# A recurrent core on one Trainium2 core: own products in quarters, norm product and block mask at other places, output products added in PSUM

## The chip, the cores and the metric

The kernel runs on one core of a Trainium2 chip as one launch. The time is that of the device in microseconds (us), the median of several executions; lower is better. The engines are TensorE (PE: matrix products into PSUM; PEld is its loading of stationary operands), VectorE (DVE), ScalarE (ACT) and GpSimd (POOL), each with an instruction queue of its own; SyncE (SP) issues most transfers. They wait for one another on semaphores. PSUM has eight banks of 512 fp32 columns on 128 partitions, and a product either overwrites or adds there.

## The reference, cut to what matters

One inference step of a two-layer backbone on 128 context and 256 latent tokens of width 1024: layer 0 mixes with gated linear attention and windowed attention, layer 1 with bidirectional RWKV-7, and each is followed by a mixture of 16 experts. All of it is fp32. The change lies in the recurrence of layer 1, which has 16 heads of 64 and two directions:

```python
def rwkv_scan(r, w, k, v, kk, a, s0):
    def step(s, inp):
        r_t, w_t, k_t, v_t, kk_t, a_t = inp
        sa = jnp.einsum('bhvk,bhk->bhv', s, -kk_t)
        s = s * w_t[:, :, None, :] + sa[..., None] * (kk_t * a_t)[:, :, None, :] + v_t[..., None] * k_t[:, :, None, :]
        return s, jnp.einsum('bhvk,bhk->bhv', s, r_t)
...
    o_f, s_f, k_f = direction(0, False, s_f0)
    o_b, s_b, k_b = direction(1, True, s_b0)
    o = o_f + o_b
```

## The kernel before, in words

The recurrence is computed by chunks of 64 tokens: 6 chunks (2 of context, 4 of latent tokens) in each of 2 directions, so 12 units. The heads go in pairs, one on partitions 0 to 63 and one on 64 to 127, and the loop over the `KC` = 8 pairs is written out engine by engine, each engine's program in its own block. There is no scheduler: the order of the code is the order of the queue.

A turn for pair `c` has two parts. `inverse_pe`, `inverse_dve` and `inverse_act` invert a triangular matrix per unit in five levels: a left product, a mask on VectorE, a right product, a subtraction. Between these stand products of the next pair's preparation and of the last pair's normalisation. Then `steps_pe`, `steps_dve` and `steps_act` go through four steps (`s` = 0 to 3). Steps 0 and 1 treat four lanes (context and latent, forward and backward), steps 2 and 3 the two latent lanes; `FIRST` and `lanes_at` say which. For both heads, a step on TensorE is:

- L2918: the state's part of the right-hand side (bank 3). VectorE copies it (L2736, `RH`).
- L2923: the state's part of the output, into columns 256 on of bank 7 (`SOLVED_BANK`). ScalarE copies it to `OS` (L2613).
- L2930: the inverse times the right-hand side, the solved rows (bank 7). VectorE (L2749) and ScalarE (L2610) store a half each into `ZV`.
- L2946: the change of the state (bank 3, steps 0 to 2). VectorE adds it to the state (L2762), which ScalarE has decayed before (`decays_act`, L2593).
- L2952: the rest of the output, from the solved rows, into the first columns of bank 7. VectorE adds it to `OS` (L2766), which raises `s_os`.

In the waits of these steps stands work for the pairs to come. `own_pe` (L2796) makes the 12 units' matrices of the next pair in banks 0 to 2 (`MATS`), six units behind the outputs of step 0 and six behind the solved rows of step 1. `norm_pe` (L2293) adds squares over a head, from ScalarE's `inputs_act` (L2209, L2210); ScalarE's `root_act` takes it up. `left_pe` (L2822) is the first level's left product of the next pair, for direction 0 behind the solved rows of step 3 into bank 4, for direction 1 at the end into bank 5; this second one is called the closing product below, as it ends the steps. VectorE masks the blocks of `MATS` that these need (`blocks_dve`, L2663), once per direction, and sums and transposes them (L2675 to L2683). `s_ma` counts own and crossed products, three a turn. GpSimd prepares operands, and adds both directions' outputs (`sum_pool`) after the last `s_os`.

## Time and profile before

| | |
|---|---|
| median of three runs | 1512.42 us (1508.44 to 1515.20) |
| the profiled execution | 1510.55 us |
| its span on the core | 1508.8 us |
| TensorE busy | 1397.9 us (93%) |
| VectorE busy | 555.5 us (37%) |
| ScalarE busy | 515.2 us (34%) |
| GpSimd busy | 332.2 us (22%) |
| mean granted clock of TensorE | 0.983 |

The span goes from the first to the last instruction of the profiled execution; the time of that execution is 1.75 us longer. Busy time of TensorE is modelled from pipelined products, so the time from one group's start to the next group's start says better what a group takes than its own duration does. A granted clock of 1.00 is 2.4 GHz. The recurrent core lies between 768 and 1108 us.

### The profile page before, as it was taken

Reading aid. Unit: us, or ns where it says so; the run is one execution under the profiler, and the core shown is the slowest. Engines: PE = TensorE matmul, PEld = TensorE weight load, DVE = VectorE, ACT = ScalarE, POOL = GpSimd, SP = SyncE. Lnnn points to the kernel's source line nnn. Section 1 sums busy time; section 2 is a strip of 40 time slices with the busy share of each in tenths; the row PEclk is TensorE's granted clock in tenths of the full one; section 3 lists DMA queues with packets and bytes.
Section 4 is the critical chain, followed back from the end, with each engine's and each line's share of the span. In section 5 each row is a group of like instructions: output and inputs, shape, how many; then the busy total and the mean of one; then the engine's idle time right before and its main releaser. Section 6 shows DMA issues by size and latency. Waiting matters only on the chain. (4 is left out here: it accounts for less than half of the span.)

```text
span 1508.8 us, 41386 instructions
## 1 busy us (share of the span) xinstructions
PE 1397.9 (93%) x17800; PEld 891.5 (59%) x17800; DVE 555.5 (37%) x1405; ACT 515.2 (34%) x1162; POOL 332.2 (22%) x360
## 2 busy tenths in 40 slices
PE   6999999989999998999989888998989899999996
PEld 3655765645555554555567777777755655555553
DVE  2053222622111114713146666667624411211126
ACT  3254331322111111311356676776422211211112
POOL 0045200100000001300255776766310200000012
PEclk9999999999999999999999999999999999999998
DMA  9637552999999998332100000000035799999991
GB/s 392 270 119 287 213 207 88 377 366 389 379 373 368 381 377 353 141 140 102 38 4 6 7 6 5 7 5 6 7 142 208 293 364 372 375 366 379 377 398 53
DMA packets 54613, 329.63 MB, mean 218 GB/s; under 512 B 6742, under 2 KB 10326, under 8 KB 19288
## 3 DMA queue, kind: packets, MB, share of 16 engines
q1 hardware_dynamic: 45008, 294.77, 50.4%
q0 software_dynamic: 5248, 19.01, 3.3%
q10 hardware_dynamic: 4232, 14.04, 2.4%
q8 instruction: 97, 1.59, 0.4%
q14 instruction: 28, 0.23, 0.0%
HBM read 305.62 MB, written 22.16 MB: 217 GB/s over the span
## 5 line engine op out<-in xcount | busy, mean ns | idle before, releaser
L1679 PE MATMUL ps<-ring,arena 128*64 128x256 f32 x2048 | 242.2, 384 | 6.0 <-ACT arena L1794 4.9
L1679 PEld LDWEIGHTS ps<-ring,arena 128*64 128x64 f32 x2048 | 141.8, 137 | 96.2 <-issue 35.1
L1689 PE MATMUL ps<-ring,arena 128*32 128x128 f32 x4096 | 131.8, 275 | 0.0
L1883 DVE TENSOR_TENSOR arena<-arena,ps 64x256 f32<-64x256 f32 (+1 forms) x128 | 40.6, 358 | 246.0 <-ACT arena L1800 246.0
L1715 PE MATMUL ps<-ring,arena 128*64 128x512 f32 x512 | 129.8, 605 | 0.0
L1799 ACT ACTIVATE arena<-ps 64x256 f32<-64x256 f32 x64 | 24.2, 378 | 307.1 <-PE ps L1679 307.1
L1933 POOL DMA_INDIRECT arena<-moe_rows,arena x12 | 11.4, 953 | 521.3 <-DMA moe_rows<-arena 518.3
L1689 PEld LDWEIGHTS ps<-ring,arena 128*32 128x32 f32 x4096 | 106.0, 110 | 25.9 <-issue 24.6
L1807 ACT ACTIVATE arena<-ps 32x256 f32<-32x256 f32 x128 | 47.9, 374 | 160.3 <-PE ps L1715 159.2
L1898 DVE COPY arena<-ps 64x512 f32<-64x512 f32 x64 | 44.0, 688 | 108.9 <-PE ps L1715 108.2
L1721 PE MATMUL ps<-ring,arena 128*32 128x256 f32 x1024 | 71.3, 388 | 0.0
L2822 PE MATMUL ps<-ring 64*64 64x64 f32 x1536 | 59.3, 224 | 10.4 <-ACT arena L2532 5.7
L1721 PEld LDWEIGHTS ps<-ring,arena 128*32 128x32 f32 x1024 | 23.4, 108 | 68.9 <-issue 51.9
L2822 PEld LDWEIGHTS ps<-ring 64*64 64x64 f32 x1536 | 51.3, 137 | 21.8 <-issue 11.1
L1886 DVE COPY arena<-ps 128x192 f32<-128x192 f32 x64 | 22.9, 358 | 100.8 <-PE ps L1706 100.8
L2454 ACT ACTIVATE arena<-ps 128x384 f32<-128x384 f32 x35 | 17.2, 491 | 115.5 <-PE ps L317 37.3
L2822 PE MATMUL ps<-ring,arena 64*64 64x64 f32 x1536 | 55.6, 221 | 0.4 <-DVE arena L2693 0.4
L2822 PEld LDWEIGHTS ps<-ring,arena 64*64 64x64 f32 x1536 | 49.3, 135 | 10.4 <-issue 5.4
L1715 PEld LDWEIGHTS ps<-ring,arena 128*64 128x64 f32 x512 | 31.6, 135 | 35.8 <-issue 29.9
L2344 DVE SCALAR_TENSOR_TENSOR arena<-arena,vecs,HT 128x384 f32<-128x384 f32 x48 | 26.2, 614 | 62.1 <-PE ps L317 37.0
L366 PE MATMUL ps<-ring,arena 128*32 128x256 f32 x512 | 34.2, 410 | 14.1 <-DMA ring<-wstream 12.8
L1924 POOL DMA_INDIRECT moe_tokens<-arena x12 | 11.7, 978 | 160.8 <-DVE arena L1612 157.7
(371 smaller groups left out, 2487.3 us busy)
## 6 DMA issues: line engine op xcount, KB each, us to landing
ring<-wstream SPq DMA_DIRECT2D x270, 1024.0 KB, 7.6
moe_rows<-arena ACTq DMA_DIRECT2D x28, 384.0 KB, 7.1
arena<-moe_tokens POOLq DMA_DIRECT2D x12, 512.0 KB, 6.6
arena<-wfirst SPq DMA_DIRECT2D x3, 1024.0 KB, 17.5
moe_rows<-arena ACTq DMA_DIRECT2D x4, 512.0 KB
XT<-xT SPq DMA_DIRECT2D x2, 768.0 KB, 5.3
consts<-cst SPq DMA_DIRECT2D x1, 1488.0 KB, 23.3
yT<-HT SPq DMA_DIRECT2D x3, 384.0 KB, 3.2
```

The lines of the kernel that those rows point to most:

```text
L366: mm = pe.matmul(bank(ADA_BANK, 256)[32 * g:32 * g + 32], SC[:, k, :], w[:, a, g, :], start=k == 0, stop=k == KC - 1)
L1679: mm = pe.matmul(bank(h, 256)[HD * x:HD * x + HD], TOKE[:, k, 0:MANY], w[:, kk, x, :], start=k == 0, stop=k == KC - 1)
L1689: mm = pe.matmul(bank(2 + h, P)[FEW * x:FEW * x + FEW], TOKE[:, k, MANY:CAP], w[:, kk, x // 2, x % 2 * P:x % 2 * P + P], start=k == 0, sto ...
L1715: mm = pe.matmul(bank(4, 512)[HD * x:HD * x + HD], HIDG[:, f, 0:MANY], w[:, f % 2, 512 * x:512 * x + 512], start=f == 0, stop=f == 3)
L1721: mm = pe.matmul(bank(5, 256)[FEW * x:FEW * x + FEW], HIDG[:, f, MANY:CAP], w[:, f % 2, 256 * x:256 * x + 256], start=f == 0, stop=f == 3)
L1799: act.activation(HIDR[HD:P, h, 0:256], bank(h, 256)[0:HD], ACT.Silu)
L1807: last = act.activation(ROWE[MANY:CAP, kept, 256 * x:256 * x + 256], bank(5, 256)[FEW * x:FEW * x + FEW], ACT.Copy)
L1883: hid = dve.tensor_tensor(x, x, bank(b, GU - 256 if b > 1 else 256)[HD:P], ALU.mult)
L1886: dve.tensor_copy(HIDG[:, 2 * h:2 * h + 2, :], ps[:, 3072:4096].rearrange("p (f s) -> p f s", f=2)[:, :, 0:CAP]).then_inc(s_tts, 1)
L1898: copy = dve.tensor_copy(ROWE[0:MANY, kept, 512 * x:512 * x + 512], bank(4, 512)[HD * x:HD * x + HD])
L2344: return dve.scalar_tensor_tensor(out=XM[x % 2][:, k, :], in0=XX[:, k, :], scalar=V[:, at:at + 1], in1=HT[:, k, :], op0=ALU.mult, op1=ALU.add)
L2822: mm = pe.matmul(bank(o, HD, HD * n)[h].rearrange("p (b j) -> p b j", b=2), dn(left)[h, d, n], right[h, d, n].unsqueeze(1).broadcast_to([H ...
```

## The change

- `own_pe` takes units in the order `OWN` and is called with three units at a time: behind the outputs of step 0, behind the solved rows of step 1, behind the outputs of step 1, behind the solved rows of step 2. It raises `s_ma` when a direction is complete, so that `s_ma` counts four a turn.
- `norm_pe` stands ahead of the solved rows of step 2 in place of behind them.
- `blocks_dve` for direction 1 stands in step 2, behind the storing of the solved rows, in place of the end of step 1.
- The output's two products go to a bank of their own (`OUT_BANK` = 5), the second adding to the first in PSUM. A product of one row of zeros (`ZERO`) with a row of constants opens the bank in each step, and the others add. ScalarE copies the sum to `OS` once, which raises `s_os`; VectorE's addition and its semaphores are gone. Bank 5 is also a bank of the inverse, so TensorE waits for `s_inv` ahead of step 0's zero product and for `s_os` ahead of the closing product.
- A memset of `ZERO` at the start of the block, and a wait of `steps_pe` for it.

```diff
@@ -2169,7 +2169,7 @@
         pool_o = Order(nc.gpsimd, s_pool)
         NINV, NLL = 2 * (NLEV + 1), 2 * NLEV
         LEFT_BANKS, RIGHT_BANKS, SIDE = (4, 5), (4, 5), 6
-        STATE_BANK, SOLVED_BANK = 3, 7
+        STATE_BANK, SOLVED_BANK, OUT_BANK = 3, 7, 5
         LORA_BANKS, FIRST_BANKS, FIRST_SIDE = (3, 7, 3, 7), (3, 4, 5, 6), 0
         MATS = ps[:, 0:2 * U2].rearrange("p (d n x i) -> p d n x i", d=2, n=NCH, x=2)
 
@@ -2608,9 +2609,10 @@
                     if s < 3:
                         act.wait_ge(s_zd, c * 3 + (s + 1))
                     act.activation(ZV[h, 0, x:x + w], lanes_of(SOLVED_BANK, w, h), ACT.Copy, scale=-1.0).then_inc(s_sw, 1)
-                    act.wait_ge(s_oz, c * 4 + (s + 1))
-                    act.wait_ge(s_sv, c * 4 + (s + 1))
-                    act.activation(OS[:, x:x + w], lanes_of(SOLVED_BANK, w, slice(0, P), 256), ACT.Copy).then_inc(s_ozc, 1)
+                    act.wait_ge(s_out, c * 4 + (s + 1))
+                    if s == 0 and c:
+                        act.wait_ge(s_osum, c)
+                    act.activation(OS[:, x:x + w], lanes_of(OUT_BANK, w, slice(0, P)), ACT.Copy).then_inc(s_os, 1)
                     if s == 1 and j is not None:
                         act.wait_ge(s_op, j)
                         inputs_act(act, j)
@@ -2658,8 +2660,7 @@
                                          op0=ALU.mult, op1=ALU.add).then_inc(s_cen, 1)
 
             def blocks_dve(dve, c, d):
-                if d == 0:
-                    dve.wait_ge(s_ma, c * 3 + 1)
+                dve.wait_ge(s_ma, c * 4 + 1 + d if c else 2)
                 block = dve.tensor_tensor(dn(AF)[:, d], MATS[:, d, :, 0, :],
                                           SBM[:, d].unsqueeze(1).broadcast_to([P, NCH, CH]), ALU.mult)
                 if d == 0:
@@ -2752,6 +2753,7 @@
                             blocks_dve(dve, nx, 0)
                         if s == 2:
                             first_level_dve(dve, 0)
+                            blocks_dve(dve, nx, 1)
                         if s == 3:
                             first_level_dve(dve, 1)
                             first_turn_dve(dve, 1)
@@ -2761,15 +2763,10 @@
                             for a, b, new in next_states(s, g):
                                 last = dve.tensor_tensor(new, new, lanes_of(STATE_BANK, w, halves[g])[:, a:b], ALU.add)
                         last.then_inc(s_zu, 1)
-                    dve.wait_ge(s_out, c * 4 + (s + 1))
-                    dve.wait_ge(s_ozc, c * 4 + (s + 1))
-                    dve_o(dve.tensor_tensor(OS[:, x:x + w], OS[:, x:x + w], lanes_of(SOLVED_BANK, w, slice(0, P)), ALU.add))
-                    dve.sem_inc(s_os, 1)
-                    if nx is not None and s == 1:
-                        blocks_dve(dve, nx, 1)
 
             @block.vector
             def _(dve):
+                dve.memset(ZERO, 0.0).then_inc(s_zero, 1)
                 dve_o.inc(dve.memset(DTF, 0.0))
                 for d in range(2):
                     blocks_dve(dve, 0, d)
@@ -2789,13 +2786,15 @@
                 pe.wait_ge(s_osq, b + 1)
                 pe.matmul(bank(SIDE), heads, OD[:, 1], start=True, stop=True).then_inc(s_var2, 1)
 
+            OWN = (0, 1, 2, 3, 4, 5, 8, 9, 10, 11, 6, 7)
+
             def own_pe(pe, c, y0, y1):
-                for y in range(y0, y1):
+                for y in OWN[y0:y1]:
                     d, n = chunks[y]
                     for g, h in enumerate(halves):
                         mm = pe.matmul(ps[h, y * P:y * P + P], KB[h, d, n, g], AR[h, d, n], start=True, stop=True)
-                if y1 == 2 * NCH:
-                    mm.then_inc(s_ma, 1)
+                    if y in (5, 7):
+                        mm.then_inc(s_ma, 1)
 
             def crossed_pe(pe, c, half):
                 for d, n in by_d[half]:
@@ -2904,6 +2903,8 @@
                 pe.matmul(bank(SIDE), heads, KKB, start=True, stop=True).then_inc(s_bo, 1)
 
             def steps_pe(pe, c, nx, j):
+                if c == 0:
+                    pe.wait_ge(s_zero, 1)
                 pe.wait_ge(s_si[c % 2], c // 2 * 32 + 32)
                 pe.wait_ge(s_zc, c + 1)
                 pe.wait_ge(s_cc, c + 1)
@@ -2919,24 +2920,27 @@
                     mm.then_inc(s_rh, 1)
                     if s:
                         pe.wait_ge(s_os, c * 4 + s)
+                    else:
+                        pe.wait_ge(s_inv, c * NINV + NINV)
+                    pe.matmul(bank(OUT_BANK, CH * len(lanes_at(s))), ZERO[0:1, :], C[0:1, 0:CH * len(lanes_at(s))],
+                              start=True, stop=False)
                     for g, h, x, a, d, n in ln:
-                        mm = pe.matmul(bank(SOLVED_BANK, CH, 256 + CH * a)[h], ZV[:, g, x], RM[:, g, d, n], start=True, stop=True)
-                    mm.then_inc(s_oz, 1)
+                        pe.matmul(bank(OUT_BANK, CH, CH * a)[h], ZV[:, g, x], RM[:, g, d, n], start=False, stop=False)
                     if s == 0:
                         pe.wait_ge(s_inv, c * NINV + NINV)
                         pe.wait_ge(s_dt, c + 1)
+                    if s == 2 and j is not None:
+                        pe.wait_ge(s_bon, c + 1)
+                        norm_pe(pe, j)
                     pe.wait_ge(s_rhs, c * 4 + (s + 1))
                     for g, h, x, a, d, n in ln:
                         mm = pe.matmul(bank(SOLVED_BANK, HD, HD * a)[h], dT[h, d, n], RH[h, a], start=True, stop=True)
                     mm.then_inc(s_so, 1)
                     if nx is not None:
-                        if s == 1:
-                            own_pe(pe, nx, NCH, 2 * NCH)
+                        if s in (1, 2):
+                            own_pe(pe, nx, NCH * s - NCH // 2, NCH * s)
                         if s == 3:
                             left_pe(pe, nx, 1, 0)
-                    if s == 2 and j is not None:
-                        pe.wait_ge(s_bon, c + 1)
-                        norm_pe(pe, j)
                     pe.wait_ge(s_sv, c * 4 + (s + 1))
                     pe.wait_ge(s_sw, c * 4 + (s + 1))
                     if s == 0:
@@ -2945,17 +2949,20 @@
                         for g, h, x, a, d, n in ln:
                             mm = pe.matmul(bank(STATE_BANK, HD, HD * a)[h], BK[:, g, d, n], ZV[:, g, x], start=True, stop=True)
                         mm.then_inc(s_st, 1)
-                    pe.wait_ge(s_ozc, c * 4 + (s + 1))
                     if s == 0:
                         pe.wait_ge(s_m1, c + 1)
                     for g, h, x, a, d, n in ln:
-                        mm = pe.matmul(bank(SOLVED_BANK, CH, CH * a)[h], ZV[h, g, x], m1[h, d, n], start=True, stop=True)
+                        mm = pe.matmul(bank(OUT_BANK, CH, CH * a)[h], ZV[h, g, x], m1[h, d, n], start=False,
+                                       stop=a == ln[-1][3])
                     mm.then_inc(s_out, 1)
                     if nx is not None:
                         if s == 0:
                             pe.wait_ge(s_op, nx + 1)
-                            own_pe(pe, nx, 0, NCH)
+                            own_pe(pe, nx, 0, NCH // 2)
+                        if s == 1:
+                            own_pe(pe, nx, NCH, NCH + NCH // 2)
                         if s == 3:
+                            pe.wait_ge(s_os, c * 4 + 4)
                             left_pe(pe, nx, 1, 1)
 
             @block.tensor
```

Where the change moves instructions (the line numbers are of each version's own). TensorE before, from the solved rows of step 1 to the state product of step 2:

```order
L2930 MATMUL ps<-ring 64x64 x8
L2796 MATMUL ps<-arena 64x128 x12
L2946 MATMUL ps<-ring,arena 64x64 x8
L2952 MATMUL ps<-ring 64x64 x8
L2918 MATMUL ps<-ring,arena 64x64 x4
L2923 MATMUL ps<-ring 64x64 x4
L2930 MATMUL ps<-ring 64x64 x4
L2293 MATMUL ps<-arena,consts 128x384
L2946 MATMUL ps<-ring,arena 64x64 x4
```

TensorE now, over the same stretch. L2937 is the solved rows, L2795 own products, L2950 the state product, L2955 and L2928 the parts of the output, L2919 the right-hand side, L2925 the zero product:

```order
L2937 MATMUL ps<-ring 64x64 x8
L2795 MATMUL ps<-arena 64x128 x6
L2950 MATMUL ps<-ring,arena 64x64 x8
L2955 MATMUL ps<-ring 64x64 x8
L2795 MATMUL ps<-arena 64x128 x6
L2919 MATMUL ps<-ring,arena 64x64 x4
L2925 MATMUL ps<-consts,arena 128x128
L2928 MATMUL ps<-ring 64x64 x4
L2293 MATMUL ps<-arena,consts 128x384
L2937 MATMUL ps<-ring 64x64 x4
L2795 MATMUL ps<-arena 64x128 x6
L2950 MATMUL ps<-ring,arena 64x64 x4
```

The own products stand there in three groups of 6 in place of one of 12, the norm product ahead of the solved rows, and the zero product between right-hand side and output.

VectorE before, from the last state addition of step 1 to that of step 2. L2766 is the output's addition, L2663 the block mask:

```order
L2762 TENSOR_TENSOR arena<-arena,ps 64x128
L2766 TENSOR_TENSOR arena<-arena,ps 128x256
L2663 TENSOR_TENSOR ring<-ps,arena 128x384
L2736 COPY ring<-ps 128x128
L2675 TENSOR_TENSOR ring<-ring 128x192
L2676 TENSOR_TENSOR ring<-ring,arena 128x192
L2749 TENSOR_SCALAR ring<-ps 64x128
L2680 TENSOR_TENSOR ring<-ring,consts 128x192
L2762 TENSOR_TENSOR ring<-ring,ps 64x128 x2
L2766 TENSOR_TENSOR arena<-arena,ps 128x128
```

VectorE now, over the same stretch. L2664 is the block mask, L2750 the storing of the solved rows, L2764 the state's addition:

```order
L2764 TENSOR_TENSOR arena<-arena,ps 64x128
L2737 COPY ring<-ps 128x128
L2676 TENSOR_TENSOR ring<-ring 128x192
L2677 TENSOR_TENSOR ring<-ring,arena 128x192
L2750 TENSOR_SCALAR ring<-ps 64x128
L2681 TENSOR_TENSOR ring<-ring,consts 128x192
L2664 TENSOR_TENSOR ring<-ps,arena 128x384
L2764 TENSOR_TENSOR ring<-ring,ps 64x128 x2
L2737 COPY ring<-ps 128x128
```

The output's additions are gone, and the block mask stands between the sums (L2681) and the state's addition of step 2.

## Rows read from the trace of the kernel before

**Rows 1.** Stretches: length, busy us (count) of PE, PEld, DVE, ACT, POOL; granted clock.

```profile
798.52:841.33 42.81, 38.28 (x850) 30.73 (x849) 28.45 (x68) 29.18 (x65) 25.41 (x26) 0.96 0.02 6
...
883.03:924.75 41.72, 37.03 (x850) 30.05 (x849) 28.50 (x68) 29.17 (x65) 28.58 (x29) 1.00 0.02 6
...
1050.90:1092.21 41.31, 36.70 (x839) 31.37 (x838) 26.89 (x66) 19.86 (x51) 18.18 (x20) 0.92 0.02 6
...
808.00:811.20 3.20, 2.03 (x41) 1.55 (x42) 2.82 (x9) 1.36 (x6) 0.00 (x0) 1.00 0.09 24
811.20:814.60 3.40, 3.26 (x30) 1.88 (x32) 1.56 (x6) 1.60 (x4) 0.78 (x1) 0.50 0.01 1
```

**Rows 2.** Timeline of PE: start, us, line, tile, shape, count [idle before <-releaser].

```profile
883.03 0.69 PE L2918 MATMUL ps<-ring,arena 128*64 128x64 f32 x16
...
884.34 0.68 PE L2930 MATMUL ps<-ring 64*64 64x64 f32 x16
886.11 0.69 PE L2946 MATMUL ps<-ring,arena 128*64 128x64 f32 x16 [1.09 <-ACT ring L2610]
886.73 0.68 PE L2952 MATMUL ps<-ring 64*64 64x64 f32 x16
887.24 1.48 PE L2796 MATMUL ps<-arena 64*64 64x128 f32 x24
888.65 0.69 PE L2918 MATMUL ps<-ring,arena 128*64 128x64 f32 x16
889.17 0.64 PE L2923 MATMUL ps<-ring 128*64 128x64 f32 x16
889.86 0.68 PE L2930 MATMUL ps<-ring 64*64 64x64 f32 x16
...
893.57 0.45 PE L2918 MATMUL ps<-ring,arena 128*64 128x64 f32 x8 [0.48 <-DVE arena L2762]
...
895.16 0.45 PE L2930 MATMUL ps<-ring 64*64 64x64 f32 x8 [0.63 <-DVE ring L2736]
895.54 0.91 PE L2293 MATMUL ps<-arena,consts 128*128 128x384 f32 x2
896.38 0.45 PE L2946 MATMUL ps<-ring,arena 128*64 128x64 f32 x8
...
897.59 0.45 PE L2918 MATMUL ps<-ring,arena 128*64 128x64 f32 x8 [0.38 <-DVE ring L2762]
...
898.44 0.45 PE L2930 MATMUL ps<-ring 64*64 64x64 f32 x8
898.72 0.91 PE L2822 MATMUL ps<-ring 64*64 64x64 f32 x24
900.17 0.45 PE L2952 MATMUL ps<-ring 64*64 64x64 f32 x8 [0.53 <-ACT arena L2613]
900.51 0.91 PE L2822 MATMUL ps<-ring 64*64 64x64 f32 x24
```

**Rows 3.** Timeline of ACT, the same columns, same turn.

```profile
885.64 0.38 ACT L2610 ACTIVATE ring<-ps 64x256 f32<-64x256 f32 x1
...
891.11 0.38 ACT L2613 ACTIVATE arena<-ps 128x256 f32<-128x256 f32 x1
...
892.05 0.60 ACT L2210 ACTIVATE arena<-arena,vecs 128x384 f32<-128x384 f32 x1
...
899.75 0.28 ACT L2613 ACTIVATE arena<-ps 128x128 f32<-128x128 f32 x1 [0.54 <-DVE ring L2749]
```

**Rows 4.** Timeline of DVE, the same columns, same turn.

```profile
886.84 0.85 DVE L2762 TENSOR_TENSOR ring<-ring,ps 64x256 f32<-64x256 f32 x2 [1.35 <-PE ps L2946]
...
894.11 0.56 DVE L2663 TENSOR_TENSOR ring<-ps,arena 128x384 f32<-128x384 f32 x1
...
896.96 0.58 DVE L2762 TENSOR_TENSOR ring<-ring,ps 64x128 f32<-64x128 f32 x2 [0.46 <-PE ps L2946]
```

**Rows 5.** Timeline of PE, products in one arrangement ahead of the core.

```profile
702.75 10.48 PE L2399 MATMUL ps<-arena,ring 128*128 128x384 f32 x32
```

More of the change, by code:

```diff
@@ L2248, in prep_pool @@
             else:
-                pool.wait_ge(s_ma, c * 3 + 3)
+                pool.wait_ge(s_ma, c * 4 + 4)
                 pool.wait_ge(s_cc, c + 1)
@@ L2513, in _ @@
                     sp.wait_ge(s_po[b], 16 * KC // 2)
+            ZERO = area(ARENA - T - P, P)
             def sum_pool(pool, b):
@@ L2648, in mask_dve @@
                 if (x, g) == (0, 0):
-                    dve.wait_ge(s_ma, c * 3 + 3)
+                    dve.wait_ge(s_ma, c * 4 + 4)
                 v, at = ((AB, C_STRICT), (RM, C_INCL))[x]
```

5 lines of the change are left out of this document (2 added, 3 removed).

## The prediction

> **What bounds the kernel now.** I read the engines' busy shares first, then the recurrent core pair by pair in the table of stretches, then one pair on TensorE's, ScalarE's and VectorE's timelines. TensorE is busy 93% of the span, so only its gaps and its own work count. The core is eight turns, one for each pair of heads. An undisturbed turn takes 41.72 us and keeps TensorE busy for 37.03 us of it [rows 1]. The change touches only the second part of a turn, the four steps, 17.5 us from the first state product (883.03) to the last product that opens the next turn (900.51) [rows 2]. I write times as us after 883.03: step 0 begins at 0, step 1 at 5.62, step 2 at 10.54, step 3 at 14.56, and the closing product (`left_pe(nx, 1, 1)`) at 17.48.
>
> The reader is to see in [rows 2] where TensorE has nothing to issue. At 3.08 it has waited 1.09 us for ScalarE's copy of the solved rows (L2946). At 10.54 (0.48) and 14.56 (0.38) it waits for the state that VectorE updates. At 12.13 (0.63) it waits for the right-hand side, which VectorE copies late, and at 17.14 (0.53) for ScalarE's copy of the state's part of the output. Between solved and state product of step 1 half of the next pair's own products (1.41 us) fills the wait fully, and in step 2 the norm product (0.84) does.
>
> **Own products in quarters.** The work is the same: two halves of 1.41 us become four quarters of 0.71 us, behind the outputs of steps 0 and 1 and behind the solved products of steps 1 and 2. In step 0 the wait for VectorE's update is then shorter than what still covers it: the state products start at 3.08 and end at 3.77, VectorE adds for 0.85, so the state is there at 4.7 [rows 4]; the quarter ends at 4.21 + 0.71 = 4.92. The wait at 10.54 gets a quarter as cover, which takes it away whole.
>
> **The output products added in PSUM.** VectorE loses four additions a turn (L2766), and ScalarE's copy now comes after both parts. The wait of 0.53 at 17.14 goes. What takes its place: the second level product of step 3 now waits for ScalarE's copy, since its bank is the output's. ScalarE has the copy (0.28 us for 128 columns, 899.75 [rows 3]) to do after the output products end, and 0.14 us went from its end to the product that it released. ScalarE waits for the output in front of its decays and the next pair's squares (L2593, L2209, L2210), so these start later; that is followed below.
>
> **The zero products** are new: one a step over the whole output, 256 columns in steps 0 and 1, 128 in steps 2 and 3, all on TensorE's path unless a wait covers them. No row shows such a product. Low end: 32 records of 384 columns in one arrangement take 10.48 us [rows 5], 0.33 each, so two records (one product) 0.66, and by columns 0.44 and 0.22. Middle: the norm product, which also stands alone between two other arrangements, takes from 895.54 to 896.38 [rows 2], 0.84 or 0.18 over the streamed price; with that, 0.62 and 0.40. High end: the group before it and the group after it each lose what a change of arrangement costs, 0.17 (0.69 from L2923 to L2930, against 0.52 from L2918 to L2923, both 16 records [rows 2]): 0.79 and 0.57. I take the middle, since the norm product is the nearest row. A price at or below nothing is excluded, as the product is extra work in TensorE's order.
>
> The row shows this: 16 records are followed after 0.52 us by a group of the same arrangement and after 0.69 by one of another. The Trainium skill's page TensorEngine Tiling (Array Packing), section Tiling Modes, says that changing the mode, not only the tile, drains TensorE; the trace agrees, with 0.17 us. By that rule alone, both changes paid in full, the sum would be that of the high end.
>
> **One turn, added up** (issue times from rows 2). Step 0: 0.52 and zero 0.62 and output of the state 0.69 put the solved products at 1.83 in place of 1.31; they end at 2.51, and ScalarE is not free for its copy before 2.61 (885.64 [rows 3]). So the zero product is hidden there, the state products stay at 3.08, and step 1 begins at 4.92.
> Step 1: 4.92 + 0.52 + 0.62 + 0.69 = 6.75 solved, 7.27 own quarter, 8.00 state product (the solved products end at 7.43 and their copies, 0.38 long on ScalarE, at 7.9, so quarter and copies finish together). Then 0.61, 0.51 and a quarter of 0.71: step 2 begins at 9.83. VectorE's update ends at 9.8.
> Step 2: state product and output 0.82, zero 0.40: the norm product may start at 11.05. It needs the squares, which ScalarE now begins only behind the output copy: outputs end at 9.29, and from copy to the end of L2210 it takes 1.54 us (891.11 to 892.65 [rows 3]), so they are there at 10.9. Norm 0.84, solved at 11.89, quarter at 12.17, state product at 12.88 (13.35 before). The norm product thus hides the late right-hand side, and a quarter of own products replaces it behind the solved products. But the second block mask (0.56) now stands on VectorE between this step's solved copy and its state update, and it needs that quarter: it starts at 13.00, ends at 13.56, the update of 0.58 ends at 14.14 [rows 4], and step 3 begins at 14.20. TensorE's gap there grows from 0.38 to about 0.5.
> Step 3: state product and output 0.85 as in rows 897.59 to 898.44, zero 0.40: solved at 15.45; 0.28, then the first level product 0.84: outputs at 16.57 (17.14 before), ending at 17.02. ScalarE's copy with its releases takes 0.45: the closing product starts at 17.47, against 17.48.
> So the middle price gives 0.0 us a turn. Three zero products lie on the path, so the low price gives -0.54 and the high one +0.51. Seven turns have a next pair: -3.8 to +3.6 us. The eighth has no own products; its step chain keeps its waits, which cover part: 0 to +0.8, taken +0.4. The rest of a turn (inverse, 24 us) starts from the closing product and keeps its own order. ScalarE enters it up to 0.4 us later against TensorE; no wait of the rows is bound there, since its first copies of the turn are needed 4 us later. What follows the core moves with it.
>
> **The clock.** Three of the first seven turns hold a fall of TensorE's granted clock to 0.50, that is from 2.4 to 1.2 GHz. Two are alike: the first takes 42.81 us at a mean of 0.96 against 41.72 at 1.00, so a fall costs 1.0 us. The one at 0.92 holds twice as much, say 2.0 [rows 1]: 4.0 us in all. Ahead of the first fall (808.00 to 811.20) TensorE was busy 2.03 of 3.20 us [rows 1], the stretch with the two waits of step 2. The change fills both with work and moves the norm product into them. I expect half of this back, -2.0 us; none and all are the bounds.
>
> **Sum.** The profiled execution took 1510.55 us, its span 1508.80 and 1.75 around it; the median of the three runs shown is 1512.42, 1.9 higher, and I carry the differences over to the median: 0.0 + 0.4 - 2.0 = -1.6, **1511 us**.
>
> **Rivals.**
> 1. *Cheap zero products and a clock that holds.* The streamed price -3.8, all falls gone -4.0, with 0.4 for the last turn: 1505. For it: the fall follows just the waits that are filled. Against it: the norm product shows an overhead wherever the arrangement changes. The Trainium skill's page TensorE: Matmul & The Clock Gate, section What's actually happening, has it that the gate throttles by default and activity releases it; the falls behind the gaps agree. By it alone the falls would go, 1509 with the middle price.
> 2. *Slower: the zero product costs what two changes of arrangement cost.* +3.6 and +0.8, with the falls as they are: 1517. It decides from a price of 0.62 and 0.40 on; each 0.1 above is 0.3 us a turn. For it: the 0.17 of L2923 to L2930. Against it: part of that drain may lie beside the zero product's own loading.
> 3. *The wait for the output copy takes the place of those removed.* If ScalarE is late with it, the closing product waits longer than 0.45, by up to the 0.53 that the old wait cost: +3.7, some 1514.5. Against it: ScalarE has nothing else to do at that place.
> 4. *The change doesn't do what it says:* the norm product, at the new place, waits for the squares and the update waits for the mask, so that step 3 begins as before at 14.56: +0.36 a turn, 2.5 us, 1513.5.
>
> **How the numbers follow.** Forecast 0.55 (its own range 1508 to 1514), rival 1 0.20, rival 2 0.15, rivals 3 and 4 0.05 each. The range takes rival 1 and rival 2 in: 1504.5 to 1517.5. Half a per cent, 7.6 us and about what can be told from no change, means below 1504.9 or above 1520. Faster by more needs all of rival 1 and a little besides: 0.07. Slower by more needs rival 2 with rival 3, or clock falls in most turns: 0.06. Within: 0.87.
>
> **What would show it.** In the profile after: the zero product's row with its time to the next start (0.62, 0.40); state product of step 1 directly behind a quarter, without a gap; no wait for the right-hand side in step 2; a wait of about 0.5 for VectorE's update ahead of step 3; a wait for ScalarE's output copy of some 0.5 ahead of the closing product; turns of 41.7 us where the clock is 1.00; fewer stretches at 0.50. The prediction is wrong if turns at full clock differ from 41.7 by over 0.5 us, or if the granted clock falls in most turns.

## The result, and the profile after

| | before | after |
|---|---|---|
| median (20 runs each, same chip) | 1511.93 us (1507.50 to 1515.77) | 1517.41 us (1512.93 to 1521.76) |
| ratio, 95% interval | | 1.004 (1.0029 to 1.0051) |
| profiled execution | 1510.55 us | 1521.27 us |
| its span | 1508.8 us | 1519.5 us |
| stretch of the core, from its first own products to the output projection | 339.62 us | 344.12 us |
| time at a granted clock of 0.50, whole span | 52.5 us | 57.7 us |

The kernel became slower by 5.5 us in the median. The forecast was 1511 us, that is no change; the measured interval excludes that. The profiled execution after is one of the longest of its 20, the one before lies below its median. The engines' busy line of the page after:

```profile
PE 1418.3 (93%) x17864; PEld 901.0 (59%) x17864; DVE 556.1 (37%) x1374; ACT 515.1 (34%) x1162; POOL 331.3 (22%) x360
```

The profiled executions lie 10.7 us apart, and 4.5 us of that is in the core. The other 6.2 lie ahead of it (2.8) and behind it (3.4), where the change moves nothing. Ahead of it the kernel after spent 27.3 us at a clock of 0.50 against 17.1; at 1.0 us for 3.4 us [rows 1] that is an estimate of 3.0 us, enough for the 2.8. Behind it, it was 25.4 us against 21.7, by the same estimate 1.1 of the 3.4; the rest stays open. What the change does by itself is therefore read in the core. The table of stretches after, columns as in [rows 1], gives the first, second and last turn with a next pair, each from its heads product (the product of 128x384 ahead of step 0) to the next:

```profile
800.60:843.15 42.55, 39.04 (x858) 31.09 (x857) 27.91 (x65) 29.14 (x65) 25.38 (x25) 1.00 0.02 6
843.15:885.77 42.62, 39.11 (x858) 31.08 (x857) 28.96 (x65) 29.13 (x65) 28.56 (x29) 1.00 0.02 6
...
1056.26:1098.09 41.83, 37.73 (x848) 31.25 (x847) 26.89 (x63) 19.89 (x51) 18.92 (x21) 0.96 0.02 6
```

An undisturbed turn takes 42.62 us; measured in the same way it took 41.70 before. That is +0.92 us, where the forecast had 0.0. The first turn, which held a fall of the clock before, now runs at 1.00, and the seventh at 0.96 in place of 0.92 [rows 1].

TensorE's timeline of one turn after, columns as in [rows 2]. Times below are again counted from the first state product, here 886.51:

```profile
886.51 0.69 PE L2919 MATMUL ps<-ring,arena 128*64 128x64 f32 x16
887.13 0.69 PE L2925 MATMUL ps<-consts,arena 1*128 1x256 f32 x2
887.75 0.69 PE L2928 MATMUL ps<-ring 128*64 128x64 f32 x16
...
890.72 0.82 PE L2795 MATMUL ps<-arena 64*64 64x128 f32 x12
891.48 0.69 PE L2919 MATMUL ps<-ring,arena 128*64 128x64 f32 x16
...
896.48 0.45 PE L2919 MATMUL ps<-ring,arena 128*64 128x64 f32 x8
896.87 0.48 PE L2925 MATMUL ps<-consts,arena 1*128 1x128 f32 x2
897.28 0.45 PE L2928 MATMUL ps<-ring 128*64 128x64 f32 x8
897.66 0.91 PE L2293 MATMUL ps<-arena,consts 128*128 128x384 f32 x2
898.50 0.45 PE L2937 MATMUL ps<-ring 64*64 64x64 f32 x8
898.78 0.82 PE L2795 MATMUL ps<-arena 64*64 64x128 f32 x12
899.62 0.45 PE L2950 MATMUL ps<-ring,arena 128*64 128x64 f32 x8
...
901.33 0.45 PE L2919 MATMUL ps<-ring,arena 128*64 128x64 f32 x8 [0.88 <-DVE ring L2764]
...
904.00 0.45 PE L2955 MATMUL ps<-ring 64*64 64x64 f32 x8 [0.35 <-DVE ring L2750]
904.90 0.91 PE L2821 MATMUL ps<-ring 64*64 64x64 f32 x24 [0.45 <-ACT arena L2615]
```

From a zero product's start (L2925) to the next group's start it is 0.62 us with 256 columns and 0.41 with 128. The own quarter (L2795) runs straight into step 1, at 4.97. Up to the state product of step 2 TensorE is 0.23 us behind the forecast (13.11 against 12.88). Then it waits 0.88 us for VectorE ahead of step 3 where 0.5 was forecast, and 0.35 more ahead of the last outputs (L2955). What VectorE does meanwhile, columns as in [rows 4]:

```profile
896.98 0.29 DVE L2737 COPY ring<-ps 128x128 f32<-128x128 f32 x1 [0.66 <-PE ps L2919]
897.30 1.54 DVE L2676 TENSOR_TENSOR ring<-ring 128x192 f32<-128x192 f32 x1
898.88 0.36 DVE L2677 TENSOR_TENSOR ring<-ring,arena 128x192 f32<-128x192 f32 x1
...
902.46 0.77 DVE L2676 TENSOR_TENSOR ring<-ring 128x192 f32<-128x192 f32 x1
```

L2676 is the first of the three sums that prepare the next pair's first level (L2675 before). It takes 1.54 us in step 2 and 0.77 in step 3, and its like in the kernel before took 0.37 and 0.34. GpSimd's timeline after over that time: L2274 scales the next pair's operands (two operations, 1.45 each), L2237 is its key product.

```profile
895.73 2.90 POOL L2274 TENSOR_TENSOR ring<-arena 128x768 f32<-128x768 f32 x2 [0.18 <-POOL arena L2267]
902.01 1.00 POOL L2237 TENSOR_TENSOR arena<-arena 128x384 f32<-128x384 f32 x1 [3.38 <-ACT arena L2227]
```

Both long sums end 0.2 us behind the end of GpSimd's work (898.84 against 898.63, 903.23 against 903.01). The same places before, GpSimd's timeline:

```profile
892.28 2.89 POOL L2274 TENSOR_TENSOR ring<-arena 128x768 f32<-128x768 f32 x2 [0.18 <-POOL arena L2267]
897.72 1.00 POOL L2237 TENSOR_TENSOR arena<-arena 128x384 f32<-128x384 f32 x1 [2.55 <-ACT arena L2227]
```

and VectorE's:

```profile
895.02 0.37 DVE L2675 TENSOR_TENSOR ring<-ring 128x192 f32<-128x192 f32 x1
...
898.59 0.34 DVE L2675 TENSOR_TENSOR ring<-ring 128x192 f32<-128x192 f32 x1
```

Counted from the first state product, the scaling lies at 9.25 to 12.14 before and at 9.22 to 12.12 after. The sums of step 2 moved from 11.99 to 10.79, since the output's addition and the block mask no longer stand ahead of them: before, they came in the last 0.15 us of GpSimd's work, and now they come into the middle of it. Over the whole core (the table of groups, VectorE; total us and mean ns of one), after:

```profile
L2676 DVE TENSOR_TENSOR ring<-ring 128x192 f32<-128x192 f32 x16 | 15.4, 959 | 0.4
```

and before:

```profile
L2675 DVE TENSOR_TENSOR ring<-ring 128x192 f32<-128x192 f32 x16 | 5.4, 340 | 0.1
```

The copy L2737, which reads PSUM, starts inside GpSimd's scaling and takes 0.29 us as ever. The Trainium skill's page SBUF — State Buffer, section Who interferes with whom, says that a VectorE instruction with two SBUF inputs and a GpSimd instruction that reads SBUF share a read interface, that this sharing is an exclusive lock, and that the order of issue decides which of the two blocks. The rows agree: a sum of two SBUF tiles waits until GpSimd's instruction ends, the copy from PSUM does not wait.

### The profile page after: what moved, and what is told of

Read it like the earlier page. It is cut to its first block and busy times, and to the rows that moved or that the text cites. A ratio compares the mean times of both kernels' runs of the same rounds, so it can differ in the third digit from the quotient of the medians.

```text
span 1519.5 us, 41393 instructions
## 1 busy us (share of the span) xinstructions
PE 1418.3 (93%) x17864; PEld 901.0 (59%) x17864; DVE 556.1 (37%) x1374; ACT 515.1 (34%) x1162; POOL 331.3 (22%) x360
## 5 line engine op out<-in xcount | busy, mean ns | idle before, releaser
L1883 DVE TENSOR_TENSOR arena<-arena,ps 64x256 f32<-64x256 f32 (+1 forms) x128 | 40.6, 358 | 247.9 <-ACT arena L1800 247.9
L366 PE MATMUL ps<-ring,arena 128*32 128x256 f32 x512 | 35.0, 420 | 13.7 <-DMA ring<-wstream 12.3
```

What stands on the lines that cost most here:

```text
L366: mm = pe.matmul(bank(ADA_BANK, 256)[32 * g:32 * g + 32], SC[:, k, :], w[:, a, g, :], start=k == 0, stop=k == KC - 1)
L1883: hid = dve.tensor_tensor(x, x, bank(b, GU - 256 if b > 1 else 256)[HD:P], ALU.mult)
```

## The experiments

The theory: the forecast missed because two operations of GpSimd, the scaling and the key product, now meet VectorE's sums. Its rivals: the zero products and the other new waits cost the 0.92 us, or the block mask ahead of the state's update does, and the long sums lie beside other work. The table has undisturbed turns in us, and times against the kernel before on the same chip:

| kernel | turn | ratio (95%) |
|---|---|---|
| before | 41.70 | |
| after | 42.62 | 1.004 (1.0029 to 1.0051) |
| after, scaling moved | 42.53 | 1.0026 (1.0008 to 1.0044) |
| after, scaling and key product moved | 41.95 | 1.002 (1.0004 to 1.0036) |
| that without zero products | 41.36 | 0.9973 (0.9952 to 0.9993) |
| that with the second mask behind the update | 41.05 | 0.9944 (0.9924 to 0.9964) |
| before, both operations moved | 41.69 | 1.0027 (1.0008 to 1.0046) |
| before, scaling done twice | 43.6 to 44.3 (with falls of the clock) | 1.0077 (1.0055 to 1.0099) |
| addition in PSUM alone | 43.07 | 1.0046 (1.0027 to 1.0064) |
| moves alone | 41.69 | 0.9999 (0.998 to 1.0017) |
| moves alone, both operations moved | 40.69 | 0.9963 (0.9943 to 0.9982) |
| that with the mask behind the update | 41.01 | 0.998 (0.9965 to 0.9995) |
| moves alone, both operations moved but the first key product | 40.70 | 0.9925 (0.9903 to 0.9946) |
| after, both moved but the first key product, no zero products, mask behind the update | 41.05 | 0.9942 (0.9927 to 0.9958) |

**The change with the scaling moved** (`a1_scale_moved`) into the next turn's inverse, behind `start_pool`; `scaled_pool` issues L2274.

```diff
                 for c in range(KC - 1):
                     key_pool(pool, c + 1)
                     start_pool(pool, c)
+                    if c:
+                        scaled_pool(pool, c, c - 1)
                     prep_pool(pool, c + 1, c - 1 if c else None, c)
-                    scaled_pool(pool, c + 1, c)
                 start_pool(pool, KC - 1)
+                scaled_pool(pool, KC - 1, KC - 2)
```

> The changed kernel with one edit: GpSimd scales the operands of the next pair (L2274, two operations of 1.45 us) not during steps 1 and 2 but in the inverse of the next turn, where it idles some 7 us. Nothing is left out. Theory (shared way to SBUF): VectorE's first sums of step 2 (two operands in SBUF) waited for GpSimd's scaling, 1.54 us in place of 0.37. So they take 0.37 again, step 3 begins about 0.5 earlier in a turn (14.3 us after the first state product in place of 14.8) and a turn at full clock takes 42.0 to 42.3 us in place of 42.62; the sums of step 3 may still meet the key product of GpSimd (0.77). Rival 1 (the block mask ahead of the state update is the cost): step 3 stays at 14.8 and a turn at 42.6. Rival 2 (zero products): a turn stays at 42.6.

The sums of step 2 are back at 0.36 us, and step 3 begins at 14.61 in place of 14.82 (14.3 expected). But the turn takes 42.53, and the expectation of 42.0 to 42.3 missed. VectorE's first sum of step 3, with GpSimd's key product beside it, shows why:

```profile
898.98 0.91 DVE L2678 TENSOR_TENSOR ring<-ring 128x192 f32<-128x192 f32 x1
```

```profile
898.67 1.00 POOL L2237 TENSOR_TENSOR arena<-arena 128x384 f32<-128x384 f32 x1 [6.33 <-ACT arena L2227]
```

The sum starts 0.2 us earlier than in the kernel after, but it still ends 0.2 behind the key product. That operation sets the time at which the outputs start (17.41 against 17.49), so taking away the first meeting alone gives little back. The kernel after has the like in its first turn: the scaling ends there ahead of the sums, only the key product is met (0.91 us), and the turn takes 42.55.

**The change with the key product moved as well** (`a2_scale_key_moved`), behind the scaling in the same loop.

```diff
                 for c in range(KC - 1):
-                    key_pool(pool, c + 1)
                     start_pool(pool, c)
                     if c:
                         scaled_pool(pool, c, c - 1)
+                    key_pool(pool, c + 1)
                     prep_pool(pool, c + 1, c - 1 if c else None, c)
```

> The changed kernel with GpSimd's scaling and its key product (L2237) both moved into the inverse of the next turn. Nothing is left out. Theory (shared way to SBUF): the first sums of steps 2 and 3 take 0.37 and 0.34 again, the second wait of step 3 (0.35 for VectorE's solved copy) goes, the closing product starts at 17.5 to 17.6 us of the turn in place of 18.39, a turn at full clock takes 41.7 to 41.9 us, and the whole is 5 to 6 us shorter than the changed kernel, level with the kernel before. Rivals 1 and 2 (mask, zero products): 42.6 us a turn and no change against the changed kernel.

The turn takes 41.95. Step 3 begins at 14.61, its outputs at 16.83 and the sums take 0.36 and 0.32. So 0.67 of the 0.92 us are the two meetings and 0.25 are not. The turn lies 0.05 above the 41.7 to 41.9 expected. Six undisturbed turns gave back 4.0 us, yet the ratio hardly moved, where the level of the kernel before was expected: the stretch from the core's first own products to the first heads product, called the first inverse below, grew from 29.55 to 33.55 us.

**The kernel before, with both operations moved** (`b2_both_moved`): the same edit, as a control.

> The kernel before with GpSimd's scaling and key product moved into the inverse of the next turn, as in a2_scale_key_moved: a control for what the move does by itself. Theory: in the kernel before the first sums met no operation of GpSimd (0.37 and 0.34 us), so a turn stays at 41.7 us, within 0.1, and the time within 2 us of the kernel before. If the move by itself makes a turn shorter, a2_scale_key_moved says less on the cause.

The turns are those of before, as expected, but the time rose by 4.1 us where at most 2 were expected. The first inverse takes 33.58 us, 4.0 more. In the profiled execution the core grew by only 2.0, since its first and its seventh turn had no falls of the clock and took 1.0 us less each. VectorE and GpSimd in the first inverse:

```profile
774.53 1.59 DVE L2678 TENSOR_TENSOR ring<-ring,arena 128x192 f32<-128x192 f32 x1
776.15 1.14 DVE L2682 TENSOR_TENSOR ring<-ring,consts 128x192 f32<-128x192 f32 x1
```

```profile
774.23 1.67 POOL L2552 TENSOR_TENSOR ring<-ring,consts 128x768 f32<-128x768 f32 x1 [2.08 <-ACT ring L2541]
776.08 0.99 POOL L2237 TENSOR_TENSOR arena<-arena 128x384 f32<-128x384 f32 x1 [0.18 <-POOL ring L2552]
```

GpSimd there in the kernel before:

```profile
774.84 1.00 POOL L2237 TENSOR_TENSOR arena<-arena 128x384 f32<-128x384 f32 x1 [3.73 <-ACT arena L2227]
...
776.52 1.54 POOL L2552 TENSOR_TENSOR ring<-ring,consts 128x768 f32<-128x768 f32 x1 [0.18 <-POOL ring L2548]
```

Without the key product ahead of it, the masked product of the inverse's start (L2552) runs 2.7 us earlier against TensorE's work. It and the key product behind it now meet the sums for direction 1, which took 0.36 each before. TensorE waits 4.5 us there in place of 2.5, and its clock falls to 0.50 for 6.8 us. The same two sums take 1.59 and 1.14 us in the kernel with the change and both operations moved. The edit thus makes a new meeting in the first inverse.

**The kernel before, with the scaling done twice** (`b1_scale_twice`): the same operations again with the same values, ahead of the signal that releases them.

> The kernel before with GpSimd's scaling done twice over in each turn (the same values into the same place, released after the second time), so that GpSimd is still at it when VectorE comes to the first sums of step 2. Theory (shared way to SBUF): one of these sums (0.37 us) waits for GpSimd's operation of 1.45 us, the state product of step 2 starts about 1 us later, a turn takes 42.4 to 43.4 us in place of 41.72 and the time rises by 5 to 12 us, though neither mask nor zero products are there. Rivals 1 and 2: GpSimd's work is waited for by nobody there, a turn stays at 41.7 and the time at that of the kernel before.

One of the later turns, VectorE, GpSimd and TensorE:

```profile
892.34 1.52 DVE L2681 TENSOR_TENSOR ring<-ring,arena 128x192 f32<-128x192 f32 x1
894.22 1.18 DVE L2685 TENSOR_TENSOR ring<-ring,consts 128x192 f32<-128x192 f32 x1
```

```profile
892.17 3.01 POOL L2279 TENSOR_TENSOR ring<-arena 128x768 f32<-128x768 f32 x2
```

```profile
894.24 0.45 PE L2951 MATMUL ps<-ring,arena 128*64 128x64 f32 x8 [0.91 <-DVE ring L2754]
```

The kernel before becomes slower once GpSimd's work is there when the sums run: the first turn, in which GpSimd has fewer operations (26 against 29 in [rows 1]) and is done earlier, takes 41.81, the second to the sixth 43.6 to 44.3, where 42.4 to 43.4 was expected. TensorE's state product, which was covered, waits 0.91 us. Not all of this is the meeting itself: from the second turn on the clock falls in every turn (3.4 or 6.8 us at 0.50), so part of the 1.9 us and more is the clock, which fell as TensorE's gaps grew. The two turns with a single fall of 3.4 us take 43.85 and 44.03; less 1.0 us for it [rows 1], they would take some 43 us, an estimate, and so 1.2 to 1.3 us is left for the meeting.

**The addition in PSUM alone** (`c1_psum_alone`): the change without the quarters, without the moves of norm product and mask. Three places of its edit against the kernel after:

```diff
-            OWN = (0, 1, 2, 3, 4, 5, 8, 9, 10, 11, 6, 7)
...
-                    if s == 2 and j is not None:
-                        pe.wait_ge(s_bon, c + 1)
-                        norm_pe(pe, j)
...
-                            own_pe(pe, nx, 0, NCH // 2)
-                        if s == 1:
-                            own_pe(pe, nx, NCH, NCH + NCH // 2)
+                            own_pe(pe, nx, 0, NCH)
```

> The kernel before with the second part of the change alone: output products added in PSUM behind a zero product, ScalarE's one copy, VectorE's additions gone; own products in halves, norm product and block mask where they were. Theory (zero products of 0.64 and 0.36 on TensorE's path, then meetings on the way to SBUF): the own half of step 1 covers nothing new, so step 1 is 0.6 us longer, steps 2 and 3 0.2 to 0.4 each, the waits of 0.48 and 0.63 shrink; a turn at full clock takes 42.1 to 42.8 us in place of 41.72, the time is 3 to 7 us over the kernel before. Rival (the cost lies in the moves): a turn stays at 41.7, within 0.2.

The turn takes 43.07, above the 42.1 to 42.8 expected. A part of it was not foreseen: a sum of step 3 takes 1.04 us beside the key product (901.52 to 902.62), and the outputs of step 3 wait 0.58 us for VectorE. So this half alone costs 1.37 us a turn, and some of that is again a meeting. Its first inverse takes 31.98 us in the profiled execution, with short sums and TensorE's waits as before (2.5 us), but with 6.8 us at 0.50.

**The moves alone** (`c2_moves_alone`): quarters, norm product and mask as in the change, and VectorE's addition of the outputs as before.

> The kernel before with the first part of the change alone: own products in quarters, norm product ahead of step 2's solved rows, second block mask in step 2; the output is added by VectorE as before and there is no zero product. Theory (shared way to SBUF): step 2 begins some 1.3 us earlier, but VectorE's first sums of step 2 then fall on GpSimd's scaling (2.9 us, which doesn't move) and one or both take over 1 us in place of 0.37, so that step 3 begins at 14.3 to 14.8 us of the turn, hardly before the 14.56 of the kernel before, and a turn takes 41.5 to 42.0 us. Without such meetings step 3 would begin near 13.9 and a turn take some 41.0 us.

An undisturbed turn takes 41.69 us and step 3 begins at 14.59, both as expected. But the first turn takes 40.83, and it is a control that the kernel itself brings along. VectorE's sums of step 2 in the first turn and in a later one:

```profile
800.46 0.35 DVE L2674 TENSOR_TENSOR ring<-ring 128x192 f32<-128x192 f32 x1
800.84 0.36 DVE L2675 TENSOR_TENSOR ring<-ring,arena 128x192 f32<-128x192 f32 x1
...
883.67 0.91 DVE L2674 TENSOR_TENSOR ring<-ring 128x192 f32<-128x192 f32 x1
884.62 1.51 DVE L2675 TENSOR_TENSOR ring<-ring,arena 128x192 f32<-128x192 f32 x1
```

GpSimd's scaling in the same two turns:

```profile
796.19 2.90 POOL L2274 TENSOR_TENSOR ring<-arena 128x768 f32<-128x768 f32 x2 [0.18 <-POOL arena L2267]
...
882.90 3.01 POOL L2274 TENSOR_TENSOR ring<-arena 128x768 f32<-128x768 f32 x2 [0.18 <-POOL arena L2267]
```

In the first turn it ends (799.09) ahead of the sums. In the later one two sums each wait for one of its two operations.

**The moves alone, with both operations of GpSimd moved** (`m1_moves_gpsimd_moved`).

> c2_moves_alone (quarters, norm product and block mask moved, output still added by VectorE) with GpSimd's scaling and key product moved into the inverse of the next turn. Theory (shared way to SBUF): in the first turn of c2_moves_alone GpSimd has no output of an earlier pair to work on, its scaling is over before VectorE's first sums, these take 0.35 and 0.36 us and the turn takes 40.83 us against 41.69 in the later ones. With the scaling out of the way all turns take 40.7 to 40.9 us at full clock, and the time lies 4 to 8 us below the kernel before. Rival (the first turn is shorter for want of the earlier pair's other work): the later turns stay at 41.5 to 41.7.

Every undisturbed turn takes 40.69 us, as expected, but the first (40.82). The moves are thus worth 1.0 us a turn once GpSimd is out of the way, and the meetings take all of it.

**That with the second block mask behind the state's update** (`m2_mask_behind_too`).

```diff
                             first_level_dve(dve, 0)
-                            blocks_dve(dve, nx, 1)
...
                         last.then_inc(s_zu, 1)
+                        if s == 2 and nx is not None:
+                            blocks_dve(dve, nx, 1)
```

> As m1_moves_gpsimd_moved, with the second block mask behind the state update of step 2. Theory: as from a3_moved_no_zero to a5_all_three (41.36 to 41.05 us), a turn loses 0.3 us more: 40.4 to 40.6 us, the time 6 to 11 us below the kernel before, at or below a5_all_three. Rival: VectorE still has its additions here, the mask then delays the copy of the right-hand side, and the turn stays at that of m1_moves_gpsimd_moved.

The turn takes 41.01 us. That misses the theory's 40.4 to 40.6, and it is 0.32 longer than without the edit, where the rival had no change; the time lies 3.7 us below the kernel before and not 6 to 11. TensorE waits less for the update (0.38, against 0.75 without this edit) but now 0.70 ahead of the state's part of the output, since the mask stands ahead of VectorE's addition of the outputs. With the addition in PSUM VectorE has no such addition; the same edit there is the run after next.

**The change with both operations moved and without zero products** (`a3_moved_no_zero`): the first product of a half opens the bank.

```diff
-                    pe.matmul(bank(OUT_BANK, CH * len(lanes_at(s))), ZERO[0:1, :], C[0:1, 0:CH * len(lanes_at(s))],
-                              start=True, stop=False)
                     for g, h, x, a, d, n in ln:
-                        pe.matmul(bank(OUT_BANK, CH, CH * a)[h], ZV[:, g, x], RM[:, g, d, n], start=False, stop=False)
+                        pe.matmul(bank(OUT_BANK, CH, CH * a)[h], ZV[:, g, x], RM[:, g, d, n], start=a == 0, stop=False)
```

> As a2_scale_key_moved, but without the zero products: the first state's output product in each half of the partitions opens the bank (its start flag clears the accumulation of the bank), the others add. Nothing is left out. Theory: the zero products cost 0.64 in step 1 and 0.36 in step 3 on TensorE's path, in step 2 less (the norm product then waits for ScalarE's squares), so a turn at full clock takes 40.8 to 41.1 us in place of 41.95 and the time falls 5 to 8 us below a2_scale_key_moved. Rival (the zero products lie beside waits that would be there without them): 41.8 to 42.0 us a turn.

The turn takes 41.36 us, so that 0.59 is gained in place of 0.85 to 1.15. The zero products cover other waits: the norm product now waits 0.45 us for ScalarE's squares (L2210), which the zero product had hidden. The Trainium skill's page PSUM — Partial Sum Buffer, section The four PSUM rules, has it that the start flag clears the written-bits of the bank on the partitions that the product writes, and that a later product overwrites where the bit is clear and adds where it is set. By that rule the zero product isn't needed, and this run bears it out.

**That with the second mask behind the update as well** (`a5_all_three`).

> As a3_moved_no_zero, and with the second block mask behind the state update of step 2 in place of ahead of it, so that TensorE doesn't wait for it. Nothing is left out. Theory: the wait ahead of step 3 (0.7 us in a2_scale_key_moved) falls by 0.3 to 0.5 us, a turn at full clock takes 40.4 to 40.8 us, and the time lies 6 to 10 us below the kernel before (ratio 0.993 to 0.996). Rival: if the mask only hides another wait, a turn takes as long as in a3_moved_no_zero.

The turn takes 41.05 us: the ratio lies where it was expected, the turn not (40.4 to 40.8), as the step before had given less. TensorE waits 0.38 us ahead of step 3 in place of 0.75, so the mask ahead of the update does cost time, 0.31 us a turn here.

**Two versions with the key product of pair 1 left ahead of the first `start_pool`**: the moves alone with both operations moved (`f1_moves_first_key_kept`), and the last kernel above (`f2_all_first_key_kept`).

```diff
                 for c in range(KC - 1):
+                    if c == 0:
+                        key_pool(pool, c + 1)
                     start_pool(pool, c)
                     if c:
                         scaled_pool(pool, c, c - 1)
-                    key_pool(pool, c + 1)
+                    if c:
+                        key_pool(pool, c + 1)
```

> The moves alone, with GpSimd's scaling and key product at the later place, but the key product of pair 1 kept ahead of the first start product (as in the kernel before). Theory (the first inverse of the core lost 4 us because GpSimd's mask product L2552, let start earlier, met VectorE's first sums of the very first turn): the stretch from the core's first own products to the first turn's heads product is 29.55 us again, not 33.5, with the sums at 0.35 and no fall of the clock there; the turns stay at 40.7; ratio to the kernel before 0.992 to 0.995. Rival (the first inverse is longer for another reason, such as the scaling's later place, or the clock falls there anyway): 33 us or more, ratio 0.996 to 0.998.

> The change with GpSimd's two operations moved, the zero products left out and the second block mask behind the state's update, and with the key product of pair 1 kept ahead of the first start product. Theory: the first inverse of the core takes 29.55 us again, turns stay at 41.05; 4 us below the same kernel with the key product moved in the first turn too; ratio 0.990 to 0.993. Rival: first inverse 33 us or more, ratio 0.994 to 0.996.

The first inverse of the second takes 29.56 us again, its sums 0.32 to 0.36, at a clock of 1.00. That of the first takes 31.00, where 29.55 and no fall were expected: its sums are as short, TensorE's waits (1.97 and 0.52) are those of before, but the clock falls for 3.4 us. TensorE, VectorE's second pair of sums and GpSimd there in the first kernel:

```profile
771.53 0.92 PE L2827 MATMUL ps<-ring 64*64 64x64 f32 x24 [1.97 <-DVE ring L2687]
772.96 1.54 PE L2827 MATMUL ps<-ring 64*64 64x64 f32 x24 [0.52 <-DVE ring L2687]
```

```profile
771.74 0.36 DVE L2680 TENSOR_TENSOR ring<-ring,arena 128x192 f32<-128x192 f32 x1
```

```profile
774.16 1.54 POOL L2552 TENSOR_TENSOR ring<-ring,consts 128x768 f32<-128x768 f32 x1 [0.18 <-POOL ring L2548]
```

So the meeting in the first inverse is gone in both. Their cores take 330.6 and 330.7 us, against 339.6 before and 344.1 after. The first gives a ratio of 0.9925 (0.9903 to 0.9946), within what was expected, and so the moves with GpSimd's two operations rearranged are faster than both kernels, 1499.5 against 1510.7 us. The second gives 0.9942 (0.9927 to 0.9958), and its 0.990 to 0.993 missed: its core became 3.65 us shorter, as expected, but its median shows only 1.4 us less than that of the kernel without this edit, which ran on another chip. Its profiled execution spent 16.2 us more at half clock outside the core than that one's. Whether that is the kernel or the run is open, and the intervals of the two versions overlap.

## Why the prediction was wrong, point by point

1. **The zero products' price: right.** Forecast 0.62 and 0.40; measured 0.62 and 0.41, and hidden in step 0. The value taken from the norm product's row held; rival 2 (0.79 and 0.57) is out.
2. **The waits that go: right.** The wait for the state ahead of step 2 is gone, and so is that for the right-hand side, behind the norm product. That for ScalarE's copy ahead of the last outputs is gone too, but 0.35 us for VectorE stand there now (point 3). Step 1 begins at 4.97 (forecast 4.92), the state product of step 2 starts at 13.11 (12.88). The own quarters take 0.76 rather than 0.71, which is some of this.
3. **The update of step 2 and "step 3 begins at 14.20": the step that failed.** It put VectorE's work there together from durations of the kernel before, and placed it at new times without asking what GpSimd does then. Step 3 begins at 14.82 and the outputs start at 17.49, where 14.20 and 16.57 were forecast. The two meetings are 0.67 us a turn (42.62 to 41.95 with both operations moved): 0.09 go with the scaling, 0.58 more with the key product. The other 0.25 are no meeting. With the scaling moved (`a1_scale_moved`), VectorE's work in step 2 is:

```profile
896.12 0.36 DVE L2683 TENSOR_TENSOR ring<-ring,consts 128x192 f32<-128x192 f32 x1
896.52 0.56 DVE L2666 TENSOR_TENSOR ring<-ps,arena 128x384 f32<-128x384 f32 x1
897.22 0.58 DVE L2766 TENSOR_TENSOR ring<-ring,ps 64x128 f32<-64x128 f32 x2
```

Counted from that turn's first state product (883.25), the mask (L2666) starts at 13.27 where the prediction had 13.00: it left out the sum ahead of it (L2683, 0.36 us), and TensorE is 0.15 late. The update (L2766) starts 0.14 behind the mask's end, which the prediction had at nothing. So step 3 begins at 14.61, 0.41 late without any meeting, and with both operations moved 0.26 of that is left at the outputs (16.83).
4. **The closing product: right in mechanism, late in time.** ScalarE's copy makes it wait 0.45, as forecast; it starts at 18.39 in place of 17.47, and that is all of the 0.92.
5. **The clock: the size came about, the reason is not shown.** The first and the fourth turn lost their falls (42.81 and 42.73 before, 1.0 us above 41.8 and 41.70), and so 2.0 us came back, as forecast. The turns are only 0.26 and 0.10 us shorter, since each also pays the new price. But the prediction put this down to the waits of step 2, which the change fills, and two controls don't bear that out. With both operations moved in the kernel before, those waits are as before, and yet the seven turns hold 3.4 us at 0.50, as after, in place of the 13.7 that the same waits held before. With the moves alone, which fill them but wait 0.8 us at another place of step 2, they hold 13.7. Each is one execution, so that the 2.0 us came out may be luck. The seventh turn's 6.8 us at 0.50 had a price of some 1.0 us and not 2.0: it takes 41.33 before, and 40.34 without a fall in the kernel before with both operations moved.
6. **The last turn:** 17.08 us from its heads product to the output projection, 16.38 before: +0.70, where 0.4 was taken from 0 to 0.8. A part of it is the clock, which was at 0.50 for its last 1.6 us and at 1.00 before.

The sum as measured: seven turns +3.8 (four undisturbed ones at +0.90 to +0.93, the first -0.26, the fourth -0.10, the seventh +0.50), the last +0.70, so +4.5 us in place of -1.6. By the prediction's own sign, 0.5 us a turn, the 0.92 says that it was wrong. No rival named the meetings. Rival 4's wait is real: with the scaling moved the update still waits for the mask and step 3 begins at 14.61, where that rival had 14.56, and this is the 0.25 us a turn that is left (rival 4 had 0.36). Rival 2's 1517 us agrees with the measured 1517.41 by luck, as its price of the zero products did not hold; the upper end of the stated range, 1517.5, was taken from it too.

## What to carry to other kernels

When an edit moves an instruction earlier, read the timelines of all engines at its new time, not only its producers': a VectorE operation that reads two SBUF tiles may fall into a GpSimd operation and wait until that ends. An engine at 22% busy that nobody waits for can set the pace in this way, and its row names no releaser; a duration that is two to four times that of its like is the sign. An operation moved out of the way lands somewhere else, and the control that moves it alone shows where.

## What the runs showed that was not expected

- A sum of 0.32 to 0.37 us took 0.77 to 1.59 us beside GpSimd, and ended about 0.2 us behind GpSimd's operation. GpSimd lost little: its scaling took 3.01 us in place of 2.90, its key product up to 1.10 in place of 1.00, its masked product 1.67 in place of 1.54.
- In the kernel before both meetings were all but missed: the sums came 0.15 us ahead of GpSimd's end (895.02 and 895.17) in step 2, and 0.13 (898.59 and 898.72) in step 3, and lost next to nothing.
- The clock went with TensorE's gaps only in part. With a new wait of 0.9 us ahead of the state product (scaling done twice) a fall came in every turn from the second on, and with waits of 4.5 us in place of 2.5 in the first inverse one of 6.8 us came there in every kernel that had them. But falls of 3.4 and 6.8 us came there too in kernels with the waits of before, and in the kernel before itself turns with the same waits ran with and without a fall (42.73 and 41.70 us).
